# Moving the sample queries and the first key scores ahead of the prompt tiles in a hybrid decoder step

## The diff under test

The query and key weights are loaded ahead of the prompt rows, and `wv`, `wz` and the key loads change places. On TensorE the query/key product follows the sample tile, its transposition follows prompt tile 1, and the other tiles and the history transposes come after. ScalarE copies the product out before it squares the prompt rows. The spreading of the queries to `qR`, before shared between VectorE and ScalarE, is all on VectorE. In the first round the first scores come before the first two gate groups, the second scores and the sample values before the last two, and VectorE's and ScalarE's programs are ordered to suit.

```diff
--- before.py
+++ after.py
@@ -282,10 +282,10 @@
         def _(sp):
             sp.dma_start(pages[:], a["page_table"].rearrange("(o b) n -> o (b n)", o=1)).then_inc(s["pt_loaded"], 16)
             sp.dma_start(xS[0:TS, :], a["x_sample"].rearrange("b t n -> (b t) n")).then_inc(s["x_loaded4"], 16)
+            sp.dma_start(wq[:, :, :], w_in[:, :, 0:DA]).then_inc(s["wq_loaded"], 16)
+            sp.dma_start(wk[:, :, :], w_in[:, :, DA:2 * DA]).then_inc(s["wk_loaded"], 16)
             for t in range(4):
                 sp.dma_start(xA[:, t, :], a["x_prompt"][0, t * P:(t + 1) * P, :]).then_inc(s[f"x_loaded{t}"], 16)
-            sp.dma_start(wq[:, :, :], w_in[:, :, 0:DA]).then_inc(s["wq_loaded"], 16)
-            sp.dma_start(wk[:, :, :], w_in[:, :, DA:2 * DA]).then_inc(s["wk_loaded"], 16)
             sp.wait_ge(s["pt_loaded"], 16)
 
             def numbers_of(c):
@@ -338,13 +338,13 @@
                 for u in range(2):
                     sp.dma_start(wu[f % 2][:, :, u, :], w_up[:, :, f * P + u * DFF:f * P + u * DFF + P]).then_inc(wu_full[f % 2], 16)
 
-            load_wz(0)
             load_k(0)
             load_k(1)
+            sp.dma_start(wv[:, :, :], w_in[:, :, 2 * DA:3 * DA]).then_inc(s["wv_loaded"], 16)
             load_k(2)
+            load_wz(0)
+            load_k(3)
             load_wz(1)
-            load_k(3)
-            sp.dma_start(wv[:, :, :], w_in[:, :, 2 * DA:3 * DA]).then_inc(s["wv_loaded"], 16)
             for c in range(4, 8):
                 load_k(c)
             for b in range(NB):
@@ -468,14 +468,7 @@
                                            ident[0:tok(t), 0:tok(t)])
                     ins.then_inc(s["xt_done"], 1)
 
-            for i in range(TT):
-                x_tile(i)
-            pe.wait_ge(s["hist_loaded"], 32)
-            for r in range(2):
-                for c in range(CT):
-                    ins = pe.transpose((OB, SM)[r][:, c * 120:(c + 1) * 120], histN[0:120, r, c * P:(c + 1) * P],
-                                       ident[0:120, 0:120])
-                ins.then_inc(s["hist_done"], 1)
+            x_tile(0)
             pe.wait_ge(s["ht_ready"], 2)
             pe.wait_ge(s["wq_loaded"], 16)
             pe.wait_ge(s["wk_loaded"], 16)
@@ -483,10 +476,20 @@
                 for e, w in enumerate((wq, wk)):
                     ins = pe.matmul(Z0[64 * e:64 * e + 64, :], hT[:, k, TP_:TOK], w[:, k, :], start=(k == 0), stop=(k == KC - 1))
             ins.then_inc(s["qk_done"], 1)
+            x_tile(1)
             pe.wait_ge(s["qk_home"], 1)
             for hp in range(HP):
                 ins = pe.transpose(Z1[:, hp * P:(hp + 1) * P], qkN[:, hp * P:(hp + 1) * P], ident)
             ins.then_inc(s["qkt_done"], 1)
+            for i in range(2, TT):
+                x_tile(i)
+
+            pe.wait_ge(s["hist_loaded"], 32)
+            for r in range(2):
+                for c in range(CT):
+                    ins = pe.transpose((OB, SM)[r][:, c * 120:(c + 1) * 120], histN[0:120, r, c * P:(c + 1) * P],
+                                       ident[0:120, 0:120])
+                ins.then_inc(s["hist_done"], 1)
 
             def sample_values():
                 pe.wait_ge(s["wv_loaded"], 16)
@@ -799,14 +802,14 @@
                     elif u == 6:
                         h2_tile(2)
 
+            pe.wait_ge(s["kown_put"], 1)
+            scores(0, 0)
             glu_group(0, 0)
             glu_group(0, 1)
-            pe.wait_ge(s["kown_put"], 1)
-            scores(0, 0)
+            scores(0, 1)
+            sample_values()
             glu_group(0, 2)
             glu_group(0, 3)
-            scores(0, 1)
-            sample_values()
             for b in range(NB):
                 scores(b, 2)
                 if b:
@@ -966,11 +969,12 @@
                 act.activation(rstd[0:m, t:t + 1], ss[0:m, t:t + 1], ACT.Sqrt, bias=epsr[0:m],
                                scale=1.0 / D).then_inc(s["x_summed"], 1)
 
-            for t in XO:
+            x_square(4)
+            act.wait_ge(s["qk_done"], 1)
+            act.activation(qkN[:, :], Z0[:, :], ACT.Copy).then_inc(s["qk_home"], 1)
+            for t in range(4):
                 x_square(t)
             act.wait_ge(s["c_loaded"], 16)
-            act.wait_ge(s["qk_done"], 1)
-            act.activation(qkN[:, :], Z0[:, :], ACT.Copy).then_inc(s["qk_home"], 1)
 
             gs = glu[:, :, GX:GLUW].rearrange("p c (b x) -> p c b x", b=NB)
 
@@ -1210,18 +1214,12 @@
                     raw = h2raw[:, n % 2, :].rearrange("p (k t) -> p k t", k=4)[:, :, 0:tok(t)]
                     act.activation(h2hi[:, 4 * j:4 * j + 4, t * P:t * P + tok(t)], raw, ACT.Copy).then_inc(s["h2_hi"], 1)
 
+            act.wait_ge(s["qr_ready"], 1)
+            spread_q(0)
             put_states()
-            act.wait_ge(s["q_put"], 1)
-            qR5 = qR[:, :, :].rearrange("p (h x) t -> p h x t", x=4)
-            for g in (2, 3):
-                for x in range(4):
-                    ins = act.activation(qR5[32 * g:32 * g + 32, :, x, :], qTs[32 * x:32 * x + 32, :, :], ACT.Copy)
-            ins.then_inc(s["qr_ready"], 1)
-            act.wait_ge(s["qr_ready"], 2)
-            spread_q(0)
+            put_scores(0, 0)
             gate_exp(0, 0)
             gate_exp(0, 1)
-            put_scores(0, 0)
             put_scores(0, 1)
             for b in range(NB):
                 if b == 6:
@@ -1380,9 +1378,9 @@
             dve.tensor_scalar(nbg, b_in[:, 16:20], -1.0, None, ALU.mult)
             dve.tensor_copy(ident16, ident)
             dve.tensor_copy(causal16, causal).then_inc(s["mask_put"], 1)
-            for i in range(1, TT):
-                x_scale(i)
-                x_home(i)
+            x_scale(1)
+            x_home(1)
+            x_scale(2)
             dve.wait_ge(s["qkt_done"], 1)
             turned_qk = Z1[:, :].rearrange("p (h e t) -> p h e t", h=HP, e=2)
             dve.tensor_tensor(qTs[:, :, :], turned_qk[:, :, 0, :], b_in[:, 0:HP].unsqueeze(2).to_broadcast([P, HP, TS]), ALU.add)
@@ -1390,7 +1388,7 @@
                               ALU.add).then_inc(s["q_put"], 1)
             dve.wait_ge(s["q_put"], 1)
             qR5 = qR[:, :, :].rearrange("p (h x) t -> p h x t", x=4)
-            for g in range(2):
+            for g in range(4):
                 for x in range(4):
                     ins = dve.tensor_copy(qR5[32 * g:32 * g + 32, :, x, :], qTs[32 * x:32 * x + 32, :, :])
             ins.then_inc(s["qr_ready"], 1)
@@ -1398,8 +1396,14 @@
             for x in range(4):
                 ins = dve.tensor_copy(kO5[0:32, :, x, :], kTs[32 * x:32 * x + 32, :, :])
             ins.then_inc(s["kown_put"], 1)
+            x_home(2)
+            x_scale(3)
+            x_home(3)
+            x_scale(4)
             turn_k(0, 0)
-            turn_k(0, 1)
+            x_home(4)
+            for u in range(1, 4):
+                turn_k(0, u)
 
             def put_sample_values():
                 dve.wait_ge(s["vs_done"], 1)
@@ -1615,13 +1619,11 @@
                         put_h2(2)
 
             gate(0)
-            turn_k(0, 2)
-            turn_k(0, 3)
+            turn_k(0, 4)
+            turn_k(0, 5)
+            reduce_scores(0, 0)
+            put_sample_values()
             glu_values(0)
-            turn_k(0, 4)
-            reduce_scores(0, 0)
-            turn_k(0, 5)
-            put_sample_values()
             turn_k(0, 6)
             turn_k(0, 7)
             reduce_scores(0, 1)
```

More of the change, by code:

```diff
@@ L469, in x_tile @@
                     ins.then_inc(s["xt_done"], 1)
-            for i in range(TT):
+            x_tile(0)
+            pe.wait_ge(s["ht_ready"], 2)
+            pe.wait_ge(s["wq_loaded"], 16)
+            pe.wait_ge(s["wk_loaded"], 16)
+            for k in range(KC):
+                for e, w in enumerate((wq, wk)):
+                    ins = pe.matmul(Z0[64 * e:64 * e + 64, :], hT[:, k, TP_:TOK], w[:, k, :], start=(k == 0), stop=(k == KC - 1))
+            ins.then_inc(s["qk_done"], 1)
+            x_tile(1)
+            pe.wait_ge(s["qk_home"], 1)
+            for hp in range(HP):
+                ins = pe.transpose(Z1[:, hp * P:(hp + 1) * P], qkN[:, hp * P:(hp + 1) * P], ident)
+            ins.then_inc(s["qkt_done"], 1)
+            for i in range(2, TT):
                 x_tile(i)
@@ L478, in _ @@
                 ins.then_inc(s["hist_done"], 1)
[L479 to L489, removed]
             def sample_values():
```

## The computation

```python
def _layer(x, moba_fn, cv_hist, ffn_hist, ...):
    h = _rmsnorm(x, g_pre_mix)
    z = h @ w_in + b_in
    q, k, v, cva, cvg = jnp.split(z, [D_ATTN, 2 * D_ATTN, 3 * D_ATTN, 3 * D_ATTN + D_CV], axis=-1)
    attn = moba_fn(q, k, v)
    glu = cva * jax.nn.sigmoid(cvg)
    glu_ext = jnp.concatenate([cv_hist, glu], axis=1)
    c = _causal_dwconv(glu_ext, w_cv_dw, b_cv_dw)
    c = jax.nn.silu(_layernorm(c, g_cv_ln, b_cv_ln))
    c = c @ w_cv_pw + b_cv_pw
    mix = jnp.concatenate([attn, c], axis=-1) @ w_out
    x = x + _rmsnorm(mix, g_post_mix)
    h = _rmsnorm(x, g_pre_ffn)
    u = h @ w_up
    u_ext = jnp.concatenate([ffn_hist, u], axis=1)
    u = _causal_dwconv(u_ext, w_ffn_dw, b_ffn_dw)
    gate, val = jnp.split(u, 2, axis=-1)
    f = (jax.nn.silu(gate) * val) @ w_down
    x = x + _rmsnorm(f, g_post_ffn)
...
```

## Where the time went without the edit

| | |
|---|---|
| device time, median of 3 runs | 1115.26 us (1110.36 to 1115.59) |
| profiled execution: its own time, its span | 1110.36 us, 1108.6 us |
| TensorE matmul busy | 960.2 us (87%) |
| VectorE busy | 663.7 us (60%) |
| ScalarE busy | 447.4 us (40%) |
| GpSimd busy | 452.2 us (41%) |
| DMA | 205.19 MB, mean 185 GB/s over the span |
| mean granted TensorE clock | 0.939 |

### One profiled run, no edit

One profiled execution on the slowest core, in us unless ns is written; L12 is line 12 of the kernel. 1 busy time (PEld: TensorE's weight loads), 2 busy tenths in 40 slices (PEclk: granted clock), 3 DMA queues, 4 the chain that ended last, 5 costly groups with the idle time before them and its releaser, 6 DMA issues.

```text
span 1108.6 us, 19588 instructions
## 1 busy us (share of the span) xinstructions
PE 960.2 (87%) x7520; PEld 708.1 (64%) x7520; DVE 663.7 (60%) x920; ACT 447.4 (40%) x893; POOL 452.2 (41%) x408
## 2 busy tenths in 40 slices
PE   3989897888978695956988887999999999999995
PEld 3547564453534453535545467999999999667663
DVE  3685774826355467664452346888888889523115
ACT  3317657666666434424132223323333333234333
POOL 1006749476481533350000324555555555323430
PEclk9999998898889798987998898999999999999998
DMA  9999999889797683996933411223222231222222
GB/s 318 317 314 319 320 301 340 271 295 328 230 331 240 228 287 121 320 367 205 337 116 99 130 39 39 77 81 102 86 77 77 77 114 39 76 74 79 76 72 85
DMA packets 155207, 205.19 MB, mean 185 GB/s; under 512 B 10097, under 2 KB 75634, under 8 KB 155072
## 3 DMA queue, kind: packets, MB, share of 16 engines
q1 hardware_dynamic: 154619, 202.33, 55.4%
q10 hardware_dynamic: 495, 1.62, 0.5%
HBM read 198.59 MB, written 5.68 MB: 184 GB/s over the span
## 4 chain that ended last, share of the span: by engine, by line
PE 63%; DVE 12%; POOL 10%; ACT 7%; issue 4%; SPq 2%; DMA 1%; POOLq 0%; DVEq 0%; ACTq 0%
POOL conv L1764 8%; PE tp L854 6%; PE z L854 6%; PE sc L854 6%; PE z L714 4%; PE z L595 3%; PE ob L854 3%; PE sm L854 3%; PE z L886 3%; PE ob L886 3%; PE tp L886 3%; PE sc L517 3%; PE z L608 2%; PE ob L571 2%; PE z L696 2%
## 5 line engine op out<-in xcount | busy, mean ns | idle before, releaser
L1764 POOL TENSOR_TENSOR conv<-conv,prod 128x576 f32<-128x576 f32 x120 | 169.9, 1416 | 101.4 <-ACT prod L1069 86.3
L1374 DVE STREAM_TRANSPOSE kT<-kN 128x2048 f32<-128x2048 f32 x64 | 145.4, 2295 | 28.7 <-PE sc L517 15.2
L1801 POOL TENSOR_TENSOR wulo<-wu,wuhi 128x2048 fp32r<-128x2048 f32 x22 | 102.2, 4647 | 27.2 <-ACT wuhi L1184 27.2
L1068 ACT ACTIVATE prod<-glu,consts 128x512 f32<-128x512 f32 x124 | 89.0, 718 | 46.8 <-POOL conv L1764 44.1
L1819 POOL TENSOR_TENSOR wdlo<-wd,wdhi 128x1024 fp32r<-128x1024 f32 x22 | 57.4, 2610 | 90.1 <-ACT wdhi L1305 90.1
L571 PE MATMUL ob<-vN,pT 128*32 128x128 f32 x2048 | 73.7, 291 | 16.9 <-DMA vN<-in_cache_v 16.9
L608 PE MATMUL z<-hT,wz 128*128 128x512 f32 x192 | 86.1, 604 | 0.0
L1671 DVE TENSOR_TENSOR fTlo<-fT,fThi 128x1152 fp32r<-128x1152 f32 x22 | 29.8, 1356 | 91.6 <-ACT fThi L1304 91.6
L571 PEld LDWEIGHTS ob<-vN,pT 128*32 128x32 f32 x2048 | 60.9, 141 | 31.9 <-DMA vN<-in_cache_v 18.6
L1418 DVE TENSOR_REDUCE small<-S 128x8 f32<-128x512 f32 x32 | 21.6, 676 | 88.5 <-ACT S L1003 88.2
L517 PE MATMUL sc<-kT,qS 128*32 128x256 f32 x1024 | 71.4, 426 | 3.3 <-DVE kT L1374 3.3
(11 more groups left out here) (312 smaller groups left out, 2520.8 us busy)
## 6 DMA issues: line engine op xcount, KB each, us to landing
kN<-in_cache_k SPq DMA_DIRECT2D x256, 256.0 KB, 4.3
vN<-in_cache_v SPq DMA_DIRECT2D x256, 256.0 KB, 4.0
wu<-in_w_up SPq DMA_DIRECT2D x44, 512.0 KB, 4.6
wd<-in_w_down SPq DMA_DIRECT2D x22, 512.0 KB, 3.6
wz<-in_w_in SPq DMA_DIRECT2D x20, 512.0 KB, 6.4
wo<-in_w_out SPq DMA_DIRECT2D x1, 4096.0 KB, 14.0
xA<-in_x_prompt SPq DMA_DIRECT2D x4, 512.0 KB, 11.9
wq<-in_w_in SPq DMA_DIRECT2D x1, 2048.0 KB, 17.9
```

Of the source, the lines that this page charges most:

```text
L1068: act.activation(dst[:, 0:TP_], glu[:, i, j:j + TP_], ACT.Copy, scale=w_cv[:, i, j:j + 1])
L1374: dve.transpose(kT[:, u % 4, :, :].rearrange("p c (i k) -> p i c k", i=4), kN[:, c % 3, :, :].rearrange("p i (c k) -> p i c k", k=32)).the ...
L1764: ins = pool.tensor_tensor(conv[:, i, :], conv[:, i, :], prod[:, n % 2, :], ALU.add).then_inc(s["prod_used"], 1)
L1801: pool.tensor_tensor(wulo[f % 2][:, :, :], wu[f % 2][:, :, :, :].rearrange("p k u n -> p k (u n)"), wuhi[f % 2][:, :, :].bitcast(F32), ALU ...
```

## A guess before measuring

The order of work on TensorE, VectorE and the load queue was taken to set the pace in the first 120 us. The second gate comes 16 us late, 13 us reach the end: 1128 us, range 1115 to 1136.

## On the chip

The kernel now needs 1.7% more time.

The kernel after takes 1133.74 us (median of 4 runs, 1130.37 to 1135.31) against 1114.9 us for the one before: ratio 1.0168, 95% interval 1.0145 to 1.019, 18.8 us slower.

What follows compares the result with a forecast made beforehand.

Steps and rivals of the forecast that it cites:

- the gain: Start: weights land near 21 instead of 27 us, product ends near 28, queries ready near 35.5, barely 1 us gained.
- the spreading, the last three tiles and two key turns: VectorE before the first scores: this work puts them near 53 us instead of 46.63.
- the second gate: First round on TensorE: starts near 90 us instead of 73.96, behind two more gate groups and key turns 6 and 7.
- about 13 us of the 16: Later rounds: of 16 us delay, 11 to 16 reach the end, 13 taken; a 5 us value wait at 117 us may shrink.
- the strongest way to the other side: Transfers, almost saturated up to 350 us, are the true bound; keys turned ahead fill gaps: about 1108 us; faster 0.10.

## Afterwards

### Why the prediction was right, and where its sizes were off

**The main cause.** The change moves the work on the four prompt tiles out of the time in which the query and key weights travel, and puts it on the path. Before, their squares, scalings, transposes and evictions ran from 10.8 to 26.9 us, while the 4 MB of weights came in until 27 us, and cost next to nothing. VectorE's last eviction of a prompt tile before the change (start us, us, instruction):

```profile
26.18 0.69 DVE L1365 TENSOR_TENSOR hT<-tp,consts 128x512 f32<-128x512 f32 x1 [0.16 <-PE tp L467]
```

After, VectorE is idle for 20.3 us while the weights land and the query/key product runs, the first prompt tile is squared at 31.85 us and the last is home at 53.0 us, 26 us later than before. The first key turn (49.55 us) stands behind three of the tiles and the scaling of the fourth, and the second key turn, the first scores and the gate groups stand behind all four. With the new loads and the new start, but the first round's order of before, the kernel took 1129.5 us, 14.9 of the 18.8 us lost. The first round's order alone on the kernel before took 1121.1 us, 6.5 us more. The sum of the two, 21.3 us, cannot be told from the 18.8 us of both together, whose interval reaches from 16.2 to 21.2 us.

**Two locks, not one.** Putting the loads alone in the new order cost 13.0 us (1127.6 us): the first prompt tile landed at 24.0 us instead of 10.8 us. Keeping the loads of before under the new orders of compute cost 22.9 us (1137.35 us), since ScalarE then squares the prompt rows behind the copy of a product that waits for its weights until 27.5 us. So each of the two holds the tiles back on its own, by where the rows stand in the load queue or by where their squares stand in ScalarE's program. Under the new orders the new loads give back 3.6 us (1137.35 to 1133.74), as the product then starts at 22.3 us. The Trainium skill, page "DMA: Bandwidth & Descriptors", section "Queues, rings and completion order", says that each DMA engine takes descriptors in the order of its ring; the trace agrees, since the rows issued behind 4 MB landed 13.2 us later. The start's order of compute without the round's was not run by itself, nor was the spreading on VectorE alone.

**Step by step.** The forecast was 1128 us, 13 us slower; 18.8 us were measured. It had the path right, in that the spreading, the prompt tiles and the key turns stand one behind another on VectorE ahead of the first scores. It did not count that the prompt rows land late behind the weights, which costs 13.0 us when the loads alone are moved; with the new orders their squares start later still, at 31.85 us, so it missed no time by that. The prediction held that

- the weights would land near 21 us and the gain be eaten by the transposition standing behind tile 1, with the queries ready near 35.5 us, 1 us ahead. The mechanism held; the size, and with it the sign, did not. The product started at 22.3 us and took 8.99 us instead of 7.04, which is 3.3 us late together; the way from its end to the queries took 6.6 us instead of the 7.5 us forecast, although on VectorE the queries stood behind the scaling of prompt tile 2 as well (36.44 to 37.20 us). So the queries were ready at 37.9 us, 1.1 us behind the kernel before.
- the spreading, the last three tiles and two key turns would put the first scores at 53 us. They came at 55.4 us: the same 2.4 us late, so this term itself was sized right. The parts that it lists, twice 2.36, 7 and twice 2.30 us, reach only 51.8 us; the 1.17 us of spreading the samples' own keys (`kOwn`), which it does not list, make up the rest.
- the second gate, which is the gate groups that follow the first sample's last scores, would start near 90 us, behind two more gate groups and key turns 6 and 7. It started at 91.3 us. Part of that closeness is luck: 53 us, 18.7 us and two groups of 4.07 us end at 79.8 us and not at the 81 us written, and this slip hid half of the 2.4 us by which the first scores were late. That the turns stand there was shown by itself: moved ahead of the gate values, they brought the second gate to 87.4 us and the kernel to 1126.7 us.
- about 13 us of the 16 would reach the end, since a wait for value loads near 117 us would shrink. This step was wrong: the wait hardly shrank, from 5.8 to 4.6 us, and the 17.4 us of delay at the second gate reached the end whole, as 18.8 us. Of the 5.8 us between forecast and measurement, 3.0 us are this term, 1.4 us the later second gate, and the last 1.4 us are less than the interval leaves open.
- the strongest way to the other side was that transfers were the bound. The load queue's standstill of 15 us did appear, but with it left at 14.8 us and only two key turns moved the kernel was faster, 1126.7 us, so it does not set the time.

TensorE's waits for values (what, for whom; us in total, times, longest), 85 to 135 us of the kernel before and 100 to 150 us of the kernel after:

```profile
PE ob L571 <- DMA vN<-in_cache_v: 5.8, 2, 4.8
```

```profile
PE ob L574 <- DMA vN<-in_cache_v: 4.6, 1, 4.6
```

Over the kernel after and five further kernels, each with a part of the change or with one step of it moved, the second gate came 10.3 to 22.6 us late in the traces and the end 6.5 to 22.9 us late by the medians. The two differ by 1.4 us at most, except with the first round's order alone, where 3.8 us came off.

Between the two profiled executions the delay grows more, from 17.5 us where VectorE ranks the first sample's blocks to 22.8 us where it ranks the fourth's. That growth is not shown to come from the change. 3.0 us of it fall in one stretch of the second round, from the sum of the softmax's denominators on TensorE over the value products to the end of the tile product behind them (154.51 to 163.43 us before, 173.44 to 185.34 us after). TensorE's windows there (stretch and its us, busy time, granted clock, DMA share, GB/s), of the kernel before and the kernel after:

```profile
156.00:160.00 4.00, 4.00 (x25) 1.00 0.89 286
```

```profile
170.00:174.00 4.00, 1.89 (x13) 0.87 1.12 333
174.00:178.00 4.00, 4.00 (x44) 0.50 0.88 257
```

After a stretch with 1.89 us of work in 4 us, the granted clock is 0.50, which is 1.2 GHz of 2.4, just as the value products and the tile product begin: the value products took 1.71 us instead of 0.87, the tile product 8.62 us instead of 7.08. But the value products took 1.71 us in the five further kernels as well, and the tile product 7.54 to 8.80 us: 8.80 us with the loads alone, 7.54 us with the first round's order alone. Only the trace of before went through this stretch at 1.00, and its execution, at 1110.36 us, lies 4.5 us under the median of its runs. Whether the slow stretch comes with the delay or is missing by chance in that one execution stays open, since no slower execution of the kernel before was traced.

### What to carry to other kernels

Before a small product is moved to the front of a program, ask what now fills the time in which its operands travel: work that ran there for nothing comes back on the path, and it comes back whether the loads or the engine order keep it out. In programs in order on several engines, look at a load's place in the queue together with the place of its first user: moved each without the other, the loads lost 13.0 us here and the engine orders 22.9 us. When a head start is counted, follow it to the first point where the old order and the new one must have the same things done; here a lead of 5 us at the product was a delay of 9 us at the first scores.

### What the runs showed of the hardware

After 10.05 us without work, TensorE's first eight matmuls of 128x512 took 1.06 to 1.11 us, nearly twice the 0.59 us of the later ones, though the granted clock reads 1.00 in every stretch of that time. TensorE's timeline of the kernel after, 21 to 29 us:

```profile
22.34 1.09 PE L477 MATMUL z<-wq,hT 128*64 128x512 f32 x1 [10.05 <-DMA wk<-in_w_in]
...
24.93 1.06 PE L477 MATMUL z<-wq,hT 128*64 128x512 f32 x1
...
26.41 0.59 PE L477 MATMUL z<-wq,hT 128*64 128x512 f32 x1
```

TensorE's window there (stretch and its us, busy time, granted clock, DMA share, GB/s):

```profile
22.00:24.00 2.00, 1.66 (x4) 1.00 1.03 421
```

This made the product 8.99 us instead of 7.04, and it was part of what the head start lost. The Trainium skill, page "TensorE: Matmul & The Clock Gate", section "Part 1: The HAM clock gate (the "warmup" mystery)", holds that the throttled clock is the default and that activity releases it. The durations here are in line with that, 1.06 against 0.59 us; the granted clock, 1.00 in this stretch, is not, so it is not shown that the clock is what slowed these matmuls. Nor is the idle time ahead shown to be needed: with the first round's order alone on the kernel before, transposes ran up to the product and its first two matmuls still took 1.12 us. Durations have to be read beside the clock's column.
